# Gated-linear input units first, ten convolution taps inside the input projection, one direction's keys on GpSimd

**Profiler page.** How to read it: one execution, slowest core, us unless ns; L and a number is a source line. 1 busy time by engine, 2 the same in 40 slices (tenths; PEclk the granted TensorE clock), 3 DMA queues, 4 the chain that set the end, 5 groups by cost and what they waited for, 6 DMA issues and landing times.

```text
span 924.1 us, 20461 instructions
## 1 busy us (share of the span) xinstructions
PE 838.9 (91%) x8812; PEld 578.4 (63%) x8812; DVE 422.7 (46%) x905; ACT 327.4 (35%) x730; POOL 138.0 (15%) x140
## 2 busy tenths in 40 slices
PE   5699889997969999999988997999589999999996
PEld 3388646865636666665555984678456666666554
DVE  0448978345412233222244799861652233232225
ACT  2457316243312332222335841451333223332322
POOL 0000110000302222224200002000012223132320
PEclk9699979999979999999997998999699999999998
DMA  9944944959999999999961466464579999999971
GB/s 373 415 142 174 410 188 183 372 183 363 405 415 417 415 414 413 416 411 414 391 242 49 165 262 258 178 252 164 231 279 388 399 415 413 414 415 411 410 289 46
DMA packets 66857, 291.00 MB, mean 315 GB/s; under 512 B 22084, under 2 KB 22564, under 8 KB 40656
## 3 DMA queue, kind: packets, MB, share of 16 engines
q1 hardware_dynamic: 47216, 279.28, 74.9%
q0 software_dynamic: 17728, 9.84, 3.6%
q10 hardware_dynamic: 1824, 0.58, 0.3%
HBM read 376.22 MB, written 1.47 MB: 409 GB/s over the span
## 4 chain that ended last, share of the span: by engine, by line
PE 69%; DMA 12%; DVE 11%; ACT 5%; issue 1%; SPq 1%; ACTq 0%; DVEq 0%
PE bank L1335 16%; PE bank L1366 8%; PE bank L1378 7%; PE bank L1008 6%; PE bank L1244 6%; PE bank L1305 5%; DMA ring<-in_moe_w 5%; PE bank L1346 5%; DMA later<-in_moe_w 3%; DMA ada<-in_ada 3%; DVE acc L1637 2%; PE bank L960 2%; PE bank L1408 1%; DMA ring<-in_win 1%; PE bank L1148 1%
## 5 line engine op out<-in xcount | busy, mean ns | idle before, releaser
L1863 DVE TENSOR_TENSOR hid<-bank,act 128x64 f32<-128x64 f32 x94 | 21.1, 224 | 250.7 <-ACT act L920 250.7
L1378 PE MATMUL bank<-sT,hT 128*128 128x256 f32 (+1 forms) x384 | 102.2, 393 | 0.0
L912 ACT ACTIVATE part<-bank 128x256 f32<-128x256 f32 x94 | 36.0, 383 | 183.1 <-PE bank L1335 182.9
L1335 PE MATMUL bank<-ring,hg 128*32 128x256 f32 x1472 | 90.7, 387 | 10.7 <-DMA ring<-in_moe_w 7.5
L1335 PE MATMUL bank<-later,hg 128*32 128x256 f32 x1536 | 93.4, 384 | 5.5 <-DMA later<-in_moe_w 4.0
L1855 DVE COPY hT<-bank 32x256 f32<-32x256 f32 x188 | 78.1, 415 | 5.8 <-PE bank L1366 2.5
L1346 PEld LDWEIGHTS bank<-cst,part 128*128 128x128 f32 x376 | 49.6, 192 | 38.7 <-ACT part L912 25.9
L1335 PEld LDWEIGHTS bank<-ring,hg 128*32 128x32 f32 x1472 | 44.3, 111 | 46.2 <-issue 12.6
L663 POOL DMA_INDIRECT ring<-in_moe_w,row_up x28 | 28.3, 1010 | 300.2 <-DVE row_down L1800 229.6
L905 ACT ACTIVATE hT<-bank 32x256 f32<-32x256 f32 x188 | 70.7, 376 | 6.6 <-PE bank L1366 3.1
L1335 PEld LDWEIGHTS bank<-later,hg 128*32 128x32 f32 x1536 | 45.4, 110 | 41.2 <-issue 10.0
(11 more groups left out here) (308 smaller groups left out, 1429.7 us busy)
## 6 DMA issues: line engine op xcount, KB each, us to landing
later<-in_moe_w SPq DMA_DIRECT2D x96, 1024.0 KB, 10.9
ring<-in_moe_w SPq DMA_DIRECT2D x96, 1024.0 KB, 11.8
ring<-in_ada SPq DMA_DIRECT2D x40, 1024.0 KB, 8.0
ring<-in_win SPq DMA_DIRECT2D x14, 1024.0 KB, 9.2
ada<-in_ada SPq DMA_DIRECT2D x8, 1024.0 KB, 15.2
ring<-in_wout SPq DMA_DIRECT2D x8, 1024.0 KB, 7.5
ops<-in_ops POOLq DMA_DIRECT2D x2, 1616.5 KB, 13.9
ring<-in_win_ckv SPq DMA_DIRECT2D x2, 768.0 KB, 8.7
```

The lines of the kernel that those rows point to most:

```text
L912: act.activation(part[:, par, :], B[4][:, 0:256], ACT.Copy).then_inc(part_ready.sem, 1)
L1335: ins = pe.matmul(B[4][CAP * c:CAP * c + CAP, 0:256], hg[:, buf, k + c % 2, c0:c0 + CAP], w[c // 2][:, (k + c % 2) * 256:(k + c % 2) * 256 ...
L1378: ins = pe.matmul(B[r][:, j * T:j * T + T], yS[rows, q % 2, (2 * r + j) * P:(2 * r + j + 1) * P], sT[rows, q % 2, :], start=(q == 0 and j ...
```

**Old kernel.**

| | before |
|---|---|
| profiled execution | 925.92 us, span 924.1 us, mean granted clock 0.951 |
| PE / DVE / ACT / POOL busy | 838.9 (91%) / 422.7 (46%) / 327.4 (35%) / 138.0 (15%) us |
| first layer, 46 to 92 us: PE busy, DVE busy, granted clock | 46.00, 29.17 us, 1.00 |
| first layer, 92 to 122 us | 23.92, 28.00 us, 0.90 |
| first layer, 122 to 164 us | 39.98, 35.78 us, 0.95 |
| a GpSimd multiply of 128x512 | 1.745 us |

**Task.**

```python
h = modulate(x, norm1_w, sh1, sc1)                        # rms_norm(x) * (1 + sc1) + sh1, both from c @ ada_w
q, k, v, g, gf, gb, u_conv, cq, ckv, krope = split(h @ w_in)
la = log_sigmoid(gf @ wg + bg) / 16                       # gf and gb: one decay per direction
o_gla = rms_norm(scan(q, k, v, la_f) + flip(scan(...la_b))) * silu(g)     # gated linear attention
a, b = split(u_conv)                                      # units A and B
o_conv = silu(layer_norm(depthwise_conv31(a * sigmoid(b))))
o_mla = attention(rms_norm(cq) @ wuq, rms_norm(ckv) @ wukv, rope keys)
x = x + g1 * (concat(o_gla, o_conv, o_mla) @ w_out)
x = x + g2 * moe(modulate(x, norm2_w, sh2, sc2))          # 1 of 4 groups, 2 of its 8 experts
```

**Modification.** The input units come in the order CKV, A, B, Q, K, CQ, V, G, and the gate products stand between the halves of unit A. The convolution input is made in the projection, and ten taps are put in among VectorE's later work there. GpSimd does the subtraction, the clamp and the multiplication of one direction's decayed keys. A ring slot that held an input unit after the first is free when its low part has been made, not when TensorE has used it. The second expert's load waits for the gated linear output instead of the convolution's. The places of `sg` and `acc` in memory are exchanged.

```diff
-U_CKV, U_Q, U_K, U_CQ, U_A, U_B, U_V, U_G = range(8)
+U_CKV, U_A, U_B, U_Q, U_K, U_CQ, U_V, U_G = range(8)
+COPIED_OUT = {win_at(u): u for u in range(1, WIN_UNITS)}
...
# SyncE, free(g)
-                    if g >= RING:
+                    if g - RING in COPIED_OUT:
+                        sp.wait_ge(*winlo_ready.at(l, COPIED_OUT[g - RING]))
+                    elif g >= RING:
                         sp.wait_ge(*unit_done.at(l, g - RING + 1))
...
                 sp.wait_ge(*cvar_psum.at(l, 1))
-                sp.wait_ge(*conv_mixed.at(l, 2))
+                sp.wait_ge(*gla_ready.at(l, 1))
                 expert(1)
...
# GpSimd
+                pool.wait_ge(*b_copied.at(l, 2))
+                pool.tensor_tensor(kdec[:, 1], cum[:, :, :, BLK // 2:BLK // 2 + 1].broadcast_to(own),
+                                   bS[:, 1].unsqueeze(2).broadcast_to(own), ALU.subtract).then_inc(pool_keys.sem, 1)
+                pool.wait_ge(*pool_keys.at(l, 1))
+                pool.tensor_scalar(kdec[:, 1], kdec[:, 1], CLAMP, None, ALU.min).then_inc(pool_keys.sem, 1)
+                pool.wait_ge(*pool_keys.at(l, 2))
+                pool.wait_ge(*copied.at(l, COPIED_K))
                 pool.wait_ge(*kde_ready.at(l, 1))
                 pool.tensor_tensor(kd[:, :, :, :], kd[:, :, :, :],
...
+                pool.wait_ge(*dke_ready.at(l, 2))
+                pool.tensor_tensor(kdec[:, 1], kdec[:, 1], kT[:, :, :, :].rearrange("p s r t -> p (s r) t").unsqueeze(2).broadcast_to(own),
+                                   ALU.mult).then_inc(pool_keys.sem, 1)
...
# ScalarE
-                act.wait_ge(*unit_done.at(l, win_at(U_Q) + 1))
-                act.activation(qT[:, :, :, :].rearrange("p s r t -> p r s t"),
...
-                input_hi(U_CQ)
+                input_hi(U_Q)
 
                 act.wait_ge(*u_ready.at(l, 1))
                 chain.link(act.activation(u1[:, :, :], u1[:, :, :], ACT.Exp))
                 act.activation(u1[:, :, :], u1[:, :, :], ACT.Ln, bias=1.0).then_inc(sp_ready.sem, 1)
...
+                input_hi(U_K)
+                act.activation(th[:, :, :].rearrange("p m t -> p (m t)"), B[4][:, :], ACT.Tanh, scale=0.5).then_inc(th_ready.sem, 1)
...
+                act.wait_ge(*unit_done.at(l, win_at(U_CQ) + 1))
+                act.activation(raw_c[:, 1:3, :].rearrange("p m t -> p (m t)"), B[5][:, :], ACT.Copy).then_inc(copied.sem, 1)
                 input_hi(U_G)
+                act.wait_ge(*copied.at(l, COPIED_CQ))
+                act.activation(sq_c[:, :, :], raw_c[:, :, :], ACT.Square).then_inc(csq_ready.sem, 1)
...
# TensorE
-                input_unit(U_Q, B[6])
-
+                pe.wait_ge(*winlo_ready.at(l, U_A))
+                input_products(B[3][:, 0:T], U_A, 0)
                 pe.wait_ge(*par_landed.at(l, 0))
                 pe.wait_ge(*copied.at(l, COPIED_GF))
                 for s in range(NS):
                     pe.matmul(B[2 * s][:, :], gfb[:, s * N:s * N + N], glaw[:, :], start=True, stop=True).then_inc(z_psum.sem, 1)
-                input_unit(U_K, B[7])
-                input_unit(U_CQ, B[5])
+                input_products(B[3][:, T:2 * T], U_A, 1).then_inc(unit_done.sem, 1)
+                input_unit(U_B, B[4])
 
                 pe.wait_ge(*la_ready.at(l, 1))
...
-                input_unit(U_A, B[3])
+                input_unit(U_Q, B[6])
+                input_unit(U_K, B[7])
+                input_unit(U_CQ, B[5])
...
                     ins = input_products(B[0][:, s * T:s * T + T], U_V, None, s)
+                    if s == 0:
+                        pe.wait_ge(*csq_ready.at(l, 1))
...
-                pe.wait_ge(*kt_ready.at(l, 2))
+                pe.wait_ge(*pool_keys.at(l, 3))
                 gla_scores(1)
...
# VectorE, after the decay
-                input_lo(U_A)
-                input_lo(U_B)
-
-
+                input_lo(U_K)
+
+                dve.wait_ge(*unit_done.at(l, win_at(U_A) + 1))
+                dve.wait_ge(*th_ready.at(l, 1))
...
+                dve.wait_ge(*glu_ready.at(l, 1))
+                input_lo(U_CQ)
+                taps(0, 1)
...
+                taps(1, 2)
+                input_lo(U_V)
...
+                taps(2, 4)
+                input_lo(U_G)
+                taps(4, 6)
...
+                ins.then_inc(cn_ready.sem, 1)
+                taps(6, 10)
+                modulation(0, B[6])
...
-                taps(0, 3)
+                taps(10, 12)
                 masked(0)
-                taps(3, 12)
+                taps(12, 19)
                 modulation(1, B[5])
...
-                taps(12, 16)
+                taps(19, 20)
                 masked(1)
...
-                taps(16, 21)
+                taps(20, 24)
...
-                taps(21, 28)
+                taps(24, CONV_K)
                 dve.wait_ge(*exp_done.at(l, 16))
...
-                taps(28, CONV_K)
```

More of the change, by code:

```diff
@@ L48 @@
 W_Q, W_K, W_V, W_G, W_GF, W_A, W_B, W_CQ, W_CKV, W_KR = 0, 256, 512, 768, 1024, 1056, 1312, 1568, 1824, 1952
-WIN = [[(W_CKV, 160), (W_GF, 32)], [(W_Q, 256)], [(W_K, 256)], [(W_CQ, 256)],
-       [(W_A, 256)], [(W_B, 256)], [(W_V, 256)], [(W_G, 256)]]
-U_CKV, U_Q, U_K, U_CQ, U_A, U_B, U_V, U_G = range(8)
+WIN = [[(W_CKV, 160), (W_GF, 32)], [(W_A, 256)], [(W_B, 256)], [(W_Q, 256)],
+       [(W_K, 256)], [(W_CQ, 256)], [(W_V, 256)], [(W_G, 256)]]
+U_CKV, U_A, U_B, U_Q, U_K, U_CQ, U_V, U_G = range(8)
 WIN_UNITS, ADA_UNITS, WOUT_UNITS = 8, 24, 4
@@ L61 @@
 WOUT_BANKS = (3, 2, 1, 6)
-ACT_STEPS, DVE_STEPS, DVE_FIRST = 5, 99, 3
+ACT_STEPS, DVE_STEPS, DVE_FIRST = 5, 98, 3
 O_UQ, O_UKV, O_CKV, O_S0, O_R, O_RB, O_END = 0, 1536, 2560, 2688, 2944, 3232, 3233
@@ L294, in build @@
             kp = ms("kp", [P, HEADS_M * KEYS])
-            acc = ms("acc", [P, 2, NS, N])
+            sg = ms("sg", [P, PAIRS, T])
             raw_c = ms("raw_c", [P, 3, T])
@@ L305, in build @@
             vS = ms("vS", [P, NS, 256])
-            sg = ms("sg", [P, PAIRS, T])
             la = ms("la", [P, NS, 512])
@@ L312, in build @@
             kdec = ms("kdec", [P, 2, NS * PAIRS, NB, N])
+            acc = ms("acc", [P, 2, NS, N])
         Ks = kp[0:QK, :].rearrange("p (h n) -> p h n", n=KEYS)
@@ L455, in build @@
         qd_ready = signal("qd_ready")
-        dk_ready = signal("dk_ready", 2)
+        dk_ready = signal("dk_ready")
+        pool_keys = signal("pool_keys", 3)
         dke_ready = signal("dke_ready", 2)
-        kt_ready = signal("kt_ready", 2)
+        kt_ready = signal("kt_ready")
         qxe_ready = signal("qxe_ready")
@@ L639, in _ @@
             for l in range(L):
+                cum = bS[:, 1].rearrange("p c (i t) -> p c i t", t=BLK)
+                own = [P, NS * PAIRS, NB, N]
+                pool.wait_ge(*b_copied.at(l, 2))
[5 more added lines that the diff above has]
+                pool.wait_ge(*copied.at(l, COPIED_K))
                 pool.wait_ge(*kde_ready.at(l, 1))
@@ L645, in _ @@
                 pool.wait_ge(*kd_ready.at(l, 1))
+                pool.wait_ge(*dke_ready.at(l, 2))
+                pool.tensor_tensor(kdec[:, 1], kdec[:, 1], kT[:, :, :, :].rearrange("p s r t -> p (s r) t").unsqueeze(2).broadcast_to(own),
+                                   ALU.mult).then_inc(pool_keys.sem, 1)
+                pool.wait_ge(*pool_keys.at(l, 3))
                 pool.wait_ge(*qs_ready.at(l, 4))
@@ L742, in input_hi @@
                     act.activation(win_hi[u % 2][:, :], ring[:, slot_at(g), :], ACT.Copy).then_inc(winhi_ready.sem, 1)
-                shifted(l, 0, x_hi, xhi_ready, lambda: input_hi(U_Q))
-                input_hi(U_K)
+                shifted(l, 0, x_hi, xhi_ready, lambda: input_hi(U_A))
+                input_hi(U_B)
                 def modulation(g, bank):
@@ L756, in _ @@
                 act.activation(gfb[0:2 * RANK, :], B[1][QK:P, T:2 * T], ACT.Copy).then_inc(copied.sem, 1)
-                act.wait_ge(*unit_done.at(l, win_at(U_Q) + 1))
-                act.activation(qT[:, :, :, :].rearrange("p s r t -> p r s t"),
-                               B[6][:, :].rearrange("p (r s t) -> p r s t", r=2, s=2), ACT.Copy, scale=DK ** -0.5).then_inc(copied.sem, 1)
-                input_hi(U_CQ)
+                input_hi(U_Q)
                 act.wait_ge(*u_ready.at(l, 1))
@@ L775, in _ @@
                     act.activation(bS[:, d, :, :].rearrange("p c t -> p (c t)"), B[2 * d][:, :], ACT.Copy).then_inc(b_copied.sem, 1)
[L776 to L781, removed]
                 act.wait_ge(*b_copied.at(l, 2))
@@ L789, in _ @@
                 ins.then_inc(kde_ready.sem, 1)
+                act.wait_ge(*unit_done.at(l, win_at(U_Q) + 1))
+                act.activation(qT[:, :, :, :].rearrange("p s r t -> p r s t"),
+                               B[6][:, :].rearrange("p (r s t) -> p r s t", r=2, s=2), ACT.Copy, scale=DK ** -0.5).then_inc(copied.sem, 1)
+                input_hi(U_CQ)
+                act.wait_ge(*par_landed.at(l, 0))
+                act.activation(ckvn[:, N:2 * N], cckv, ACT.Copy).then_inc(ctxT_copied.sem, 1)
```

(85 more changed lines are left out.)

**After the run.** The edit cost 2.6% of the run time.

The changed kernel takes 947.85 us (median of 4 runs, 945.62 to 949.85) against 923.93 us before: ratio 1.026, 95% interval 1.0232 to 1.0287, so 24 us slower. The profiled execution took 949.85 us, its span is 948.1 us, its mean granted clock 0.946.

The account below looks back on a forecast made before the run. The mixer was taken as bound by TensorE, waiting on VectorE; 5.5 - 2.6 in the first layer and 4.6 - 2.6 in the second made about 5 us, perhaps 1 us more from the clock: 918.2 us, range 913.5 to 922.5.

Parts of the forecast that it names:

- Three passes less for VectorE: Mixer: the change takes three passes of 128x2048 from VectorE, the multiply alone 2.29 us.
- the sum: Both layers' mixer: 5.5 - 2.6 us gained in the first, 4.6 - 2.6 in the second, about 5 us.
- this way to be slower: Mixer: GpSimd's passes hold up VectorE's and just-in-time low parts delay TensorE; 2 to 4 us per layer, about 926; slower 0.11.
- the low parts that it named: Mixer, units Q, K and CQ: low parts now made just in time might each make TensorE wait.
- The 4.6 us wait for the modulation vector is the taps' queue: Mixer, each layer: 12.68 us of taps run just ahead of the second modulation vector; moving ten taps earlier removes TensorE's wait.
- The new wait for the decay: Mixer, after the gate products: decay ready near 64.1, TensorE near 61.9, so about 2.2 us lost per layer.
- the squares: Mixer: a new wait of some 0.4 us per layer for the norm's squares.
- idle for 2.25 us ahead of the last low part: Mixer: VectorE idles 2.25 us there for a copy whose slot loaded late; slots now load some 6 us earlier.
- The clock: Mixer: the granted clock, 0.90 around the old wait, may give another 1 us back.
- 0.9 more in the first layer of before: Mixer, first layer: TensorE's single wait of 0.9 us for a low part was to go.

**Why the prediction was wrong.**

It forecast 918.2 us, some 6 us faster; the kernel became 24 us slower, 947.85 for 923.93 (ratio 1.0232 to 1.0287).

**The main cause: a GpSimd pass holds up VectorE, and VectorE's order is what TensorE waits on.** In the changed kernel GpSimd's subtraction and clamp run at 70.55 to 80.48 us of the first layer, and VectorE's subtractions and clamp of the queries' decay, placed there, take 4.75 and 5.74 us instead of 1.29 and 0.69, 8.5 us more. The low part of input unit CQ, the third thing behind them in VectorE's list, is made at 85.36 us, though ScalarE had its high part ready at 77.32, and TensorE stands for 7.0 us. With the three passes given back to VectorE the kernel took 934.79 us: 13 to 14 of the 24 us. That it is the running of the passes, not the wait for their results, is shown by the kernel before with two such passes added, whose results VectorE overwrites and never waits for: 938.01 us, 13 more than the kernel before on the same chip (924.90), VectorE's subtractions 8.19 us instead of 1.29. The same hold, from a copy that GpSimd always made, is 5 to 6 us more of the 24; it is told below.

The hold looks like one for a whole instruction, not a sharing of speed: a held VectorE instruction ends about its own length after GpSimd's (0.55 us for one of 0.69). GpSimd is held in the same way: its multiplication took 6.72 us instead of 4.51 where a VectorE multiplication of 2.28 us had begun 0.03 us before it. One row doesn't fit: with the two passes added, a held subtraction ended 1.2 us before the recorded end of GpSimd's clamp; why stays open. The hold was seen on instructions with two sources in SBUF (a subtraction, a tap, an addition) and on the clamp from SBUF to SBUF; the rotation's product from a PSUM bank ran in its usual 0.69 us in the midst of a GpSimd multiplication. The Trainium skill says the same, in "SBUF — State Buffer", section "Who interferes with whom": the two engines share one pair of ports, taken by an instruction for its whole length, by GpSimd always, by VectorE for two SBUF inputs or a two-port mode. The traces here agree, with the numbers above and but for that one row.

**"Three passes less for VectorE" was booked as relief.** This is the step that failed: the prediction took the three passes off VectorE's list and put nothing in the sum for what they do to it from GpSimd. They had cost VectorE 2.28, 1.23 and 2.29 us, 5.8 in a layer. The hold costs it 8.5 us at the queries' decay and 4.3 at the tap beside the multiplication. Moving them alone, in the kernel before, made it slower: 934.98 us. The prediction did name this way to be slower, at 2 to 4 us a layer beyond its sum, and gave slower a chance of 0.11; the result lies some 15 us a layer beyond that sum, so its size was wrong, and with it the chance. Of the low parts that it named, for units Q, K and CQ, only CQ's was waited for (and V's, 1.1 us, in the second layer). The trace of before had the sign: of two clamps of one shape on VectorE, the first ran beside a GpSimd multiplication of 76.14 to 77.89 us, the second alone.

```profile
76.77 2.20 DVE L1581 TENSOR_SCALAR kdec<-kdec 128x2048 f32<-128x2048 f32 x1
...
83.41 1.23 DVE L1581 TENSOR_SCALAR kdec<-kdec 128x2048 f32<-128x2048 f32 x1
```

**"The 4.6 us wait for the modulation vector is the taps' queue" was wrong.** Ahead of that vector eighteen tap instructions took 12.68 us before; after, fourteen take 6.37, 0.455 us each, which makes 8.2 for eighteen. The other 4.5 us are GpSimd's two passes for the rotation, which hold two of the eighteen, in the trace of before (VectorE's and then GpSimd's timeline, the two instructions by themselves):

```profile
112.75 2.48 DVE L1637 SCALAR_TENSOR_TENSOR acc<-zp,vecs,acc 128x256 f32<-128x256 f32 x1
...
115.16 2.96 DVE L1637 SCALAR_TENSOR_TENSOR acc<-zp,vecs,acc 128x256 f32<-128x256 f32 x1
```

```profile
112.61 2.34 POOL L647 TENSOR_TENSOR xn<-Qs,cst 32x1024 f32<-32x1024 f32 x1 [34.73 <-ACT Qs L817]
115.02 2.82 POOL L654 COPY kp<-kr 32x3072 f32<-32x3072 f32 x1
```

In two runs of the kernel before, the one with the three passes moved alone and the one with two added, GpSimd's passes for the rotation came only after the same eighteen instructions, and these took 8.21 and 8.20 us. The change moved the taps from under the passes; the copy then met the addition of the rotated queries (3.33 us for 1.22), and much of the saved 4.6 us came back as a wait of 3.1 us. With the keys on VectorE again and the copy issued after that addition, the wait fell from 3.1 to 0.9 us and the time from 934.79 to 928.67 us: 5 to 6 more of the 24.

**What was right.** The 4.6 us wait for the modulation vector did go, though not for the reason given. The new wait for the decay was forecast at 2.2 us and is 2.3 in each layer; the squares at 0.4 and are 0.8. VectorE no longer stands idle for 2.25 us ahead of the last low part, as the earlier loading of its slot was to bring; it doesn't either with the three passes back on VectorE. None of it weighs against the rest.

**The clock was booked as a gain of 1 us.** It became a loss: in the 7.0 us wait the granted clock falls to 0.50 (the 1.2 GHz level), and CQ's 48 products take 8.72 us instead of the 5.75 to 5.94 of such a unit before, nearly 3 us in the first layer.

**What is left.** With the keys on VectorE and the copy moved, 4.6 us by the medians remain (ratio 1.0029 to 1.006). There TensorE waits 2.3 (decay), 2.0 (low part of unit V), 0.9 (squares), 0.9 (queries) and 0.5 us (masked operand) in a layer, 6.6 together, against 4.6 saved, and 0.9 more in the first layer of before. The waits account for about 3 us; the mixer's two stages for 2.8 us of the profiled executions. The rest was not taken apart. The earlier slots, the later load of the second expert and the exchanged places in memory weren't tried by themselves; they are in this kernel too, so with the new order they come, in sum, to what is left.

**What to carry to other kernels.**

Before work is moved from VectorE to an idle GpSimd, look at what VectorE does in that time: here an instruction with two SBUF sources, or a clamp within SBUF, stood still for what was left of the GpSimd pass, and where VectorE's order fed the bottleneck most of that was paid (8.5 us held, 7.0 us waited), and again in clock. In a trace the sign is a group whose mean is too long for its shape and which ends a fixed time after a GpSimd row; hold two runs of the same shape side by side before "long queue" is written on it. A wait that such a hold caused wasn't removed here by moving the work from under it: the hold fell on the next instruction.

**What was not expected of the hardware.**

GpSimd needed 5.68 us for a clamp of 128x2048 with one source, more than the 4.15 us of its subtraction with two; VectorE does the same clamp in 1.23 us undisturbed. Up to 0.45 us of the 5.68 may be a wait for VectorE's subtraction, which ran to 75.25. And small shifts of time are dear: one GpSimd multiplication of 4.51 us in each layer, standing beside one tap ahead of a low part, cost 9.3 us in all (944.11 against 934.79 us on the same chip), while a hold on a tap with less behind it (3.37 us for 0.87) made TensorE wait 0.5 us in each layer.
